# Per-branch signals and in-bank gated sums in the attention heads and the merging of a three-block transformer kernel

### What is the reference?

```python
def mla_branch(c_q, c_kv, k_r, ...):          # 8 heads, softmax over 64-token chunks
    ...
        s = (jnp.einsum('bqhd,bkhd->bhqk', q_nope[:, q0:kend], k_nope[:, :kend])
             + jnp.einsum('bqhr,bkr->bhqk', q_rope[:, q0:kend], k_rope[:, :kend]))
        ...
        p = jax.nn.softmax(s, axis=-1).astype(v.dtype)
        outs.append(jnp.einsum('bhqk,bkhd->bqhd', p, v[:, :kend]))
...
for l in range(DEPTH):                         # DEPTH = 2
    ...
    y_a = mla_branch(...) @ w_br_a[l]
    y_b = pool_branch(p_in, pool_w[l], pool_scale[l]) @ w_br_b[l]
    y_c = sgu_branch(s_u, s_v, g_sgu_v[l], sgu_w[l], sgu_b[l]) @ w_br_c[l]
    y_d = conv_branch(cv_b, cv_c, cv_x, conv_w[l]) @ w_br_d[l]
    gates = jax.nn.sigmoid(gate_logits.astype(jnp.float32)).astype(x.dtype)
    ...
    merged = (gates[:, :, 0] * y_a + gates[:, :, 1] * y_b
              + gates[:, :, 2] * y_c + gates[:, :, 3] * y_d)
    x = x + rmsnorm(merged @ w_out[l], g_post_mix[l])
    ...                                        # SwiGLU feed-forward
# the last block, of another kind, ends its mixing in the same way with two branches:
y = jax.nn.sigmoid(m_a) * (o_na @ w_br_na) + jax.nn.sigmoid(m_b) * (o_gla @ w_br_gla)
return y @ w_o
```

### Which lines change?

In the head loop TensorE now signals `branch_done` after the first and after the second of the three branch products, and `blocks_done` after the third; VectorE waits for each in its turn. The gated products of branches 1 and 2 are written back to their own PSUM bank and are added to `acc` from there, and the bank is freed after the sum. In merging TensorE signals `at_done` after the first of the two products; VectorE writes the gated product and the sum into the bank, ScalarE and VectorE make `mrg_hi` and `mrg_lo` from the bank, and the bank is freed after `mrg_lo`. `did` counts an instruction on VectorE's own semaphore and waits for its end; the small memsets carry signals of work that was waited for.

```diff
@@ -293,6 +293,7 @@
                 "br_lo_ready", "q_rope_ready", "k_rope_ready"))
         staged, scored, negmax_ready, prob_ready, prob_turned, prob_t_ready, pv_done, acc_ready = (sem(n) for n in (
             "staged", "scored", "negmax_ready", "prob_ready", "prob_turned", "prob_t_ready", "pv_done", "acc_ready"))
+        branch_done, at_done = sem("branch_done"), sem("at_done")
         prob_normed, oa_hi_ready, masks_ready = sem("prob_normed"), sem("oa_hi_ready"), sem("masks_ready")
         mrg_ready, mrg_hi_ready, mrg_lo_ready = (sem(n) for n in ("mrg_ready", "mrg_hi_ready", "mrg_lo_ready"))
         silu_done, f_ready, f_hi_ready, f_lo_ready = (sem(n) for n in ("silu_done", "f_ready", "f_hi_ready", "f_lo_ready"))
@@ -544,7 +545,7 @@
                             for k in range(4):
                                 last = product(bank[2 + j][:, :], (3 * pr + odd) % 2, 4 * j + k, at_hi[:, k, :],
                                                at_lo[:, k, :], k == 0, k == 3)
-                        last.then_inc(blocks_done, 1)
+                            last.then_inc(at_done if j == 0 else blocks_done, 1)
 
             def w_out(l, b_out, which, at, odd=0):
                 _, _, _, _, m_hi, m_lo, _ = at
@@ -701,7 +702,7 @@
                             for k in range(2):
                                 last = product(bank[j][:, :], 1, 2 * j + k, br_hi[:, 2 * j + k, :],
                                                br_lo[:, 2 * j + k, :], k == 0, k == 1)
-                        last.then_inc(blocks_done, 1)
+                            last.then_inc(branch_done if j < 2 else blocks_done, 1)
                     free(3, use("head", 3, i, l))
                     pe.wait_ge(prob_t_ready, 32 * l + 8 * i + 8)
                     for kt in range(TT):
@@ -1136,7 +1137,7 @@
                         for j in range(2):
                             m = 4 * i + 2 * pr + j
                             act.wait_ge(mrg_ready, 8 * l + m + 1)
-                            run(m_hi[:, m, :], tmp[:, 2 + j, :], ACT.Copy).then_inc(mrg_hi_ready, 1)
+                            run(m_hi[:, m, :], bank[2 + j][:, :], ACT.Copy).then_inc(mrg_hi_ready, 1)
 
             act.dma_start(const[:, :], io["const"]).then_inc(const_loaded, 16)
             act.dma_start(g_pre[:, :], io["g_pre"][0]).then_inc(g_pre_loaded, 16)
@@ -1558,24 +1559,28 @@
             def merging(l, b_bra, which, at):
                 at_hi, at_lo, gates, sums, m_hi, m_lo, _ = at
                 with dve.Fori(0, 2) as i:
+                    step.enter(i, 4)
                     for pr in range(2):
                         b0 = b_bra + 6 * i + 3 * pr
                         for j in range(2):
                             m = 4 * i + 2 * pr + j
                             n = which("bra", 2 + j, 2 * i + pr, l)
-                            dve.wait_ge(blocks_done, b0 + 3)
+                            if j == 0:
+                                dve.wait_ge(at_done, 4 * l + 2 * i + pr + 1)
+                            else:
+                                dve.wait_ge(blocks_done, b0 + 3)
                             dve.wait_ge(bank_free[j], which("bra", j, 2 * i + pr, l) + 2)
-                            v.tensor_tensor(tmp[:, j, :], gates[:, j, :], bank[2 + j][:, :], ALU.mult)\
-                                .then_inc(bank_free[2 + j], 1)
-                            dve.wait_ge(bank_free[2 + j], n + 2)
-                            dve.wait_ge(mrg_lo_ready, 8 * l + 4 * i + 2 * pr + 2)
-                            v.tensor_tensor(tmp[:, 2 + j, :], sums[:, m, :], tmp[:, j, :], ALU.add)\
-                                .then_inc(mrg_ready, 1)
+                            out = bank[2 + j][:, :]
+                            did(v.tensor_tensor(out, gates[:, j, :], out, ALU.mult))
+                            v.tensor_tensor(out, sums[:, m, :], out, ALU.add).then_inc(mrg_ready, 1)
                         for j in range(2):
                             m = 4 * i + 2 * pr + j
                             dve.wait_ge(mrg_hi_ready, 8 * l + m + 1)
-                            v.tensor_tensor(m_lo[:, m, :], tmp[:, 2 + j, :], m_hi[:, m, :].bitcast(F32),
-                                            ALU.subtract).then_inc(mrg_lo_ready, 1)
+                            v.tensor_tensor(m_lo[:, m, :], bank[2 + j][:, :], m_hi[:, m, :].bitcast(F32),
+                                            ALU.subtract).then_inc(bank_free[2 + j], 1)
+                            dve.wait_ge(bank_free[2 + j], which("bra", 2 + j, 2 * i + pr, l) + 2)
+                            v.memset(credit[:, 11:12], 0.0).then_inc(mrg_lo_ready, 1)
+                    step.leave(2)
 
             def modulation(l, t):
 
@@ -1742,7 +1747,7 @@
                     low(2 + c, s_u[:, c, :], 5 + c)
 
                 with dve.Fori(0, HEADS // 2) as i:
-                    step.enter(i, 12)
+                    step.enter(i, 18)
                     for u in K_NOPE_USE:
                         evacuated(u)
                     dve.wait_ge(br_lo_ready, 6 * l + 6)
@@ -1771,20 +1776,26 @@
                             dve.wait_ge(prob_turned, 4 * h + kt + 1)
                             v.tensor_copy(prob_t[:, s, at_t:at_t + (TT - kt) * P], bank[4 + kt][:, 0:(TT - kt) * P])\
                                 .then_inc(prob_t_ready, 1)
-                        dve.wait_ge(blocks_done, b0 + 4)
                         for j in range(3):
-                            n = use("head", j, 2 * (2 * i + s) + 1, l)
-                            dve.wait_ge(bank_free[j], n + 1)
+                            if j < 2:
+                                dve.wait_ge(branch_done, 2 * h + j + 1)
+                            else:
+                                dve.wait_ge(blocks_done, b0 + 4)
+                            dve.wait_ge(bank_free[j], use("head", j, 2 * (2 * i + s) + 1, l) + 1)
                             if j == 0:
                                 dve.wait_ge(acc_ready, h + 1)
-                            dst = acc[:, m, :] if j == 0 else tmp[:, j, :]
-                            v.tensor_tensor(dst, gate[:, j, :], bank[j][:, :], ALU.mult).then_inc(bank_free[j], 1)
-                            dve.wait_ge(bank_free[j], n + 2)
-                            if j == 1:
-                                did(v.tensor_tensor(acc[:, m, :], acc[:, m, :], tmp[:, j, :], ALU.add))
-                            if j == 2:
-                                v.tensor_tensor(acc[:, m, :], acc[:, m, :], tmp[:, j, :], ALU.add)\
-                                    .then_inc(acc_ready, 1)
+                                did(v.tensor_tensor(acc[:, m, :], gate[:, j, :], bank[j][:, :], ALU.mult))
+                                v.memset(credit[:, 10:11], 0.0).then_inc(bank_free[j], 1)
+                            else:
+                                did(v.tensor_tensor(bank[j][:, :], gate[:, j, :], bank[j][:, :], ALU.mult))
+                                if j == 1:
+                                    did(v.tensor_tensor(acc[:, m, :], acc[:, m, :], bank[j][:, :], ALU.add))
+                                    v.memset(credit[:, 10:11], 0.0).then_inc(bank_free[j], 1)
+                                else:
+                                    v.tensor_tensor(acc[:, m, :], acc[:, m, :], bank[j][:, :], ALU.add)\
+                                        .then_inc(bank_free[j], 1)
+                        dve.wait_ge(bank_free[2], use("head", 2, 2 * (2 * i + s) + 1, l) + 2)
+                        v.memset(credit[:, 10:11], 0.0).then_inc(acc_ready, 1)
                     dve.wait_ge(oa_hi_ready, 4 * l + i + 1)
                     v.tensor_tensor(oa_lo[:, i, :], bank[3][:, :], oa_hi[:, i, :].bitcast(F32), ALU.subtract)\
                         .then_inc(bank_free[3], 1)
@@ -2074,7 +2085,7 @@
             ffn(B2_FFN, lambda b: use_2("ffn", b, 0, 0), FT * DEPTH)
             add_gated(B2_FFN + 2 * FT, 3, M_GATE2, "down")
 
-PER_LAYER = 157
+PER_LAYER = 189
```

### What did one profiled run look like?

How to read it: one execution, slowest core, us unless ns; L and a number is a source line. 1 busy time by engine, 2 the same in 40 slices (tenths; PEclk the granted TensorE clock), 3 DMA queues, 4 the chain that set the end, 5 groups by cost and what they waited for, 6 DMA issues and landing times.

```text
span 2681.9 us, 34531 instructions
## 1 busy us (share of the span) xinstructions
PE 2557.1 (95%) x11928; PEld 2059.3 (77%) x11928; DVE 1156.6 (43%) x1582; ACT 580.5 (22%) x996; POOL 1798.2 (67%) x816
## 2 busy tenths in 40 slices
PE   7989999999999898999999999989999999899999
PEld 5867777688887686777768888768877777688887
DVE  3654434544455465434354445554226753311100
ACT  2132311311100213331221110032313431211100
POOL 5756677588887475667758888725432447588887
PEclk9989999999999899999999999989988999999999
DMA  3212222223354121222213235501112212232233
GB/s 126 87 63 82 79 89 86 71 94 101 110 204 172 57 87 63 86 78 87 93 65 100 96 109 205 196 31 56 48 55 65 77 56 94 65 100 94 96 113 104
DMA packets 70212, 250.83 MB, mean 94 GB/s; under 512 B 8305, under 2 KB 8433, under 8 KB 70001
## 3 DMA queue, kind: packets, MB, share of 16 engines
q1 hardware_dynamic: 66816, 241.74, 27.0%
q10 hardware_dynamic: 3312, 7.95, 0.9%
HBM read 247.56 MB, written 2.10 MB: 93 GB/s over the span
## 4 chain that ended last, share of the span: by engine, by line
PE 69%; issue 11%; POOL 9%; DMA 7%; DVE 3%; ACT 1%; SPq 0%; POOLq 0%; DVEq 0%; ACTq 0%
PE bank L462 16%; PE bank L458 16%; PE bank L459 16%; DMA w_raw<-weights 6%; POOL w_lo L384 5%; POOL w_hi L381 4%; PE bank L412 3%; PE bank L414 3%; PE bank L413 3%; PE bank L685 1%; PE bank L418 1%; PE bank L419 1%; PE bank L420 1%; PE bank L484 1%; PE bank L710 1%
## 5 line engine op out<-in xcount | busy, mean ns | idle before, releaser
L381 POOL TENSOR_TENSOR w_hi<-w_raw,one 128x1024 fp32r<-128x1024 f32 x405 | 778.2, 1922 | 843.0 <-PE bank L462 501.6
L384 POOL TENSOR_TENSOR w_lo<-w_raw,w_hi 128x1024 fp32r<-128x1024 f32 x405 | 1021.5, 2522 | 31.8
L458 PE MATMUL bank<-act_hi,w_hi 128*128 128x512 f32 x1840 | 732.6, 398 | 21.0 <-DVE acc L1781 9.5
L459 PE MATMUL bank<-act_lo,w_hi 128*128 128x512 f32 x1840 | 721.4, 392 | 0.0
L462 PE MATMUL bank<-act_hi,w_lo 128*128 128x512 f32 x1904 | 470.4, 389 | 0.0
L458 PEld LDWEIGHTS bank<-act_hi,w_hi 128*128 128x128 f32 x1840 | 348.7, 190 | 107.0 <-issue 17.9
L462 PEld LDWEIGHTS bank<-act_hi,w_lo 128*128 128x128 f32 x1904 | 357.4, 188 | 74.4
L459 PEld LDWEIGHTS bank<-act_lo,w_hi 128*128 128x128 f32 x1840 | 348.6, 189 | 75.5 <-issue 3.8
L458 PE MATMUL bank<-f_hi,w_hi 128*128 128x512 f32 x528 | 206.8, 392 | 0.0
L459 PE MATMUL bank<-f_lo,w_hi 128*128 128x512 f32 x528 | 206.6, 391 | 0.0
L462 PE MATMUL bank<-f_hi,w_lo 128*128 128x512 f32 x528 | 132.5, 391 | 0.0
(11 more groups left out here) (388 smaller groups left out, 3514.9 us busy)
## 6 DMA issues: line engine op xcount, KB each, us to landing
w_raw<-weights SPq DMA_DIRECT2D x405, 512.0 KB, 3.4
mod_raw<-mods SPq DMA_DIRECT2D x48, 512.0 KB, 4.2
bias<-bias ACTq DMA_DIRECT2D x8, 512.0 KB, 4.4
resid<-x SPq DMA_DIRECT2D x8, 256.0 KB, 5.2
out<-resid ACTq DMA_DIRECT2D x8, 256.0 KB, 4.2
params<-params ACTq DMA_DIRECT2D x2, 534.5 KB, 3.6
ctx_raw<-ctx SPq DMA_DIRECT2D x1, 1024.0 KB, 4.7
second<-second SPq DMA_DIRECT2D x1, 972.5 KB, 6.7
```

The source lines that it names most:

```text
L381: nc.gpsimd.tensor_tensor(w_hi[:, j, :], w_raw[:, j, :], one[:, 0:1].to_broadcast([P, 1024]), ALU.mult)\
L384: nc.gpsimd.tensor_tensor(w_lo[:, j, :], w_raw[:, j, :], w_hi[:, j, :].bitcast(F32), ALU.subtract).then_inc(blocks_split, 1)
L458: mm(out, w_hi[:, slot, tile * P:tile * P + P], rows_hi, start=start, stop=False)
L459: mm(out, w_hi[:, slot, tile * P:tile * P + P], rows_lo, start=False, stop=False)
```

### How long did it take before?

| | before |
|---|---|
| median of 3 runs | 2681.16 us (2674.22 to 2688.09) |
| profiled execution, time | 2683.64 us |
| profiled execution, span | 2681.9 us |
| TensorE matmul busy | 2557.1 us (95%) |
| GpSimd busy | 1798.2 us (67%) |
| VectorE busy | 1156.6 us (43%) |
| ScalarE busy | 580.5 us (22%) |
| mean granted TensorE clock | 0.966 |

### Did it help?

The edit saved 1.0% of the run time.

The changed kernel took 2655.18 us, median of 4 runs (2650.86 to 2660.58), against 2683.92 us for the kernel before (4 runs, 2674.22 to 2688.09). The ratio is 0.9899, 95% interval 0.9865 to 0.9933, so 1.0% faster, clear of noise: 27 us by the ratio, with an interval of 18 to 36 us. The profiled executions have spans of 2658.8 and 2681.9 us, 23.1 us apart.

The account below looks back on a forecast made before the run. TensorE, busy for 95% of the span, was taken to bound the kernel. Gains of 11 us at eight head ends and 11 us at three merging ends gave 2681 - 22 = 2659 us, range 2649 to 2671.

Parts of the forecast that it names:

- TensorE is what bounds the kernel, and only its waits count: Whole kernel: TensorE is busy for 95% of the span, so the change is worth what it takes from TensorE's waits.
- Eight head ends at 1.4 us each: After each pair's first head: a signal per branch frees bank 0 earlier and removes TensorE's wait, 8 x 1.4 = 11 us.
- way to less: Slow clock elsewhere, freed time partly lost waiting for split weights or softmax: half left, 2670 us; chance within 0.5%: 0.21.
- The chain at the end of merging: Last product to last low part: about 3.6 us against some 4.8 us of other tiles, so the wait before w_out goes.
- The half clock behind that wait: End of merging: granted clock 0.84 over 10 us costs a further 1.6 us and goes; with the wait, 3 x 3.6 us.
- GpSimd and the added memsets cost nothing: VectorE, 43% busy, takes added memsets and waits for nothing; GpSimd's weight splitting keeps about half a microsecond slack per block.

### Why was the prediction right?

The prediction was 2659 us, from waits that TensorE would lose; measured were 2655 us. Where 22 us of gain were forecast, the two profiled executions lie 23.1 us apart, and the timed runs 27 us, with an interval of 18 to 36. The main cause of the gain is the removal of eleven waits of TensorE: eight after the first head of each pair for PSUM bank 0 (1.2 us each), and three before `w_out`, the product that follows merging, for the last low parts of its rows (1.9 us each, with a stretch at half clock behind them). Matmul by matmul, the eight places gained 11.1 us, the three 11.8 us, and everything else a net 0.2 us. With the head loop changed alone, its eight places gained 11.1 us, and with merging changed alone, its three gained 11.8 us, so place by place they add up. The timed runs of these two kernels, 8 and 9 us faster than before, are too scattered to show the same.

- **TensorE is what bounds the kernel, and only its waits count.** Right. VectorE lost 31 us of busy time (1156.6 to 1125.3) and gained 72 instructions, and what is left outside these places is a net 0.2 us. The head loop of the first block had TensorE busy for 189.26 of 194 us before and has it for 194.00 after.

- **Eight head ends at 1.4 us each, by the signal for each branch.** The size was right (1.39 us each), the reason only half. The prediction gave the whole gain to the earlier release of bank 0. With the signals alone, and products and sums through SBUF as before, the wait for bank 0 went and a head end gained only 0.73 us: TensorE reached the next head's scores earlier and waited up to 0.55 us for the staged keys. VectorE was late with them because its last sum, with both operands in SBUF, took 1.5 us, so that the first of the three copies after it, and not the second as in the full change, was the one that took 2.5 us. The in-bank sums alone (gated products and sums kept in their PSUM bank, no early signal) gave the heads nothing (-0.2 us). Signals alone, in-bank sums alone and both are worth 5.9, -0.2 and 11.1 us there: one takes away the wait, the other the next one that it would have run into. The prediction named such a next wait as its way to less, but it did not work out what would come next at this place, and no term of its 1.4 us says that the in-bank sums are needed to reach it. So the size is in part luck, and even after the change the margin is small: the copy of the keys ends at 240.05 us and the scores start at 240.18.

```profile
236.75 0.42 DVE L1761 COPY q_st<-q_rope 32x512 f32 x1
237.18 2.52 DVE L1762 COPY q_st<-q_nope 64x512 f32 x1
239.63 0.42 DVE L1763 COPY k_st<-k_nope 64x512 f32 x1
240.17 0.95 PEld L686 LDWEIGHTS bank<-k_st,q_st 100*128 100x128 f32 x6 [0.31 <-issue]
240.18 1.24 PE L686 MATMUL bank<-k_st,q_st 100*128 100x128 f32 x5
```

- **The chain at the end of merging: about 3.6 us from the last product to the last low part, against some 4.8 us of other tiles.** Right: the last matmul of the attention branch's product starts at 427.02 us, the last low part is signalled at 430.69, 3.67 us later, and it is wanted at 432.06, 5.04 us later. The in-bank sums do more here than the signal: alone they gave 10.6 us at the three places, the signal alone 7.0 us, both 11.8; and in the one execution profiled of each alone no half clock stands at these places.

- **The half clock behind that wait, 1.6 us each.** The size was right and the certainty was not. In the profiled execution of the kernel before, the granted clock fell from 2.4 to 1.2 GHz behind all three waits of 1.9 us (a mean of 0.81 of full speed over the 9 us around each), which cost about 1.5 us each (1.36 and 1.58 us where it could be told apart). With merging left as it was and only the head loop changed, the same three waits were followed by it once, and once again with merging left as it was and one more VectorE product in the heads. So some 4.5 of the 23.1 us stand on how the clock happened to go in that execution; they are not a fixed part of what the wait costs.

- **GpSimd and the added memsets cost nothing.** Right within the net 0.2 us: at the line of the branch and `w_out` products TensorE's waits for the low weights are 6.3 us before and 6.5 after. At one other line they grew from 0.4 to 2.1 us, at the same two matmuls, which stand ahead of the two head loops, where nothing was changed. A memset takes 0.06 us; with it ahead of the release of bank 0 and no early signal, the eight waits grew from 9.5 to 10.5 us, so it is free only because the signal comes early.

### What carries over to other kernels?

On an engine that is busy for nearly all of the span, a change is worth the waits that it takes from that engine, with the clock that falls behind them, and the sum is made place by place. When a wait is taken away, look for the next semaphore on the same engine and ask whether its producer moves forward too: here the signal alone got half of the gain in the heads, and the other half came from shortening what the producer did next. With GpSimd working in SBUF at the same time, leaving one operand of a VectorE sum in PSUM can shorten it: the slow sums went from 2.05 to 0.69 us.

### What did the runs show of the hardware?

A sum on VectorE with both operands in SBUF, begun while a GpSimd instruction runs, ended 0.55 us after that instruction did, however much of it was left. Before the change two sums of the same shape and the same tiles stood in the head loop. All 16 times the first began 0.16 us before the end of a GpSimd instruction and the second 1.5 us before it, and they took 0.70 and 2.06 us. With one operand in PSUM both take 0.69 us, also the second, which runs wholly inside a GpSimd instruction (from 235.91 us, beside GpSimd's from 234.95 to 236.85). Instructions by line, nanoseconds minimum/median/maximum, first of the kernel before and then of the kernel after:

```profile
L1784 DVE TENSOR_TENSOR acc<-acc,tmp x16: 703/704/706, 186.2 to 1235.5; 128x512 f32 x16
L1786 DVE TENSOR_TENSOR acc<-acc,tmp x16: 2053/2056/2058, 187.6 to 1237.0; 128x512 f32 x16
```

```profile
L1792 DVE TENSOR_TENSOR acc<-acc,bank x16: 686/686/689, 184.0 to 1218.6; 128x512 f32 x16
L1795 DVE TENSOR_TENSOR acc<-acc,bank x16: 686/687/687, 185.7 to 1220.2; 128x512 f32 x16
```

GpSimd loses as well: its `w_lo`, begun 0.23 us into the first sum, took 2.73 us, and the one that starts at 231.63 us in the changed kernel, with no such sum beside it, takes 2.41 us. In the changed kernel GpSimd's `w_lo` runs from 236.92 us for 2.50 us, and the copy of the queries that starts in it at 237.18 takes 2.52 us instead of 0.42, ending 0.28 us after it: the delay did not vanish with the in-bank sums, it moved on to the next instruction that touches only SBUF.

The Trainium skill, page "SBUF — State Buffer", section "Who interferes with whom", has this as a rule: VectorE and GpSimd share one pair of SBUF ports under an exclusive lock, an instruction of VectorE with two SBUF inputs contends with GpSimd's reads, and one with at most one SBUF input outside the two-port modes does not. The traces agree: beside a GpSimd instruction the sum took 2056 ns with both operands in SBUF and 687 ns with one in PSUM.

TensorE's clock fell from 2.4 to 1.2 GHz behind a wait of 1.9 us in 3 of 3 places of one execution, in 1 of 3 in one execution each of two other kernels with the same waits (the third place both times), and in none of the three places with waits of 1.3 us and the eight with waits of 1.7 us. What decided between the places was not tried.

The time of a single execution moves by more than either part of this change is worth: 15 runs of the kernel before lie between 2673.74 and 2687.52 us, and one trace gained 7.6 us in places that nothing had changed, 7.5 of them where its clock was lower for a shorter time.
